# Reordering the input stream of a hybrid MLA and SSD layer: token halves for the first tile of u, a rope and dt tile summed earlier, one modulation term on ScalarE

## The chip, the core and the metric

The kernel runs on one core of a Trainium2 chip (trn2). The metric is the device time of one launch in microseconds. All inputs lie in HBM, and one launch computes one layer for one sequence of 1024 tokens with a model width of 1024.

## The reference

The layer modulates its input by a conditioning vector, projects it once, runs two branches on parts of the projection, and joins them. All of it is float32.

```python
mod = c @ w_ada + b_ada
shift, scale, gate = mod[:, :D], mod[:, D:2 * D], mod[:, 2 * D:]
u = x * (1.0 + scale[:, None, :]) + shift[:, None, :]
proj = u @ w_in
q_lat, kv_lat, z_attn, xbc, dt_raw, z_ssm = split_last(proj, IN_SPLITS)
o_attn = mla_branch(q_lat, kv_lat, ...) * silu(z_attn)
o_ssm = ssd_branch(xbc, dt_raw, z_ssm, ...)
mixed = concatenate([o_attn, o_ssm], -1) @ w_out
return layer_norm(ALPHA * x + gate[:, None, :] * mixed, ln_g, ln_b)
```

What matters here is the beginning: the sums `c @ w_ada` for shift and scale, u, and the first columns of `u @ w_in`: q_lat, kv_lat with its 64 rope columns, and the 16 columns of dt.

## The kernel before, in words

The program is written engine by engine (`block.sync`, `block.gpsimd`, `block.tensor`, `block.scalar`, `block.vector`), each with its own fixed order of instructions, and semaphores between them. Nothing is scheduled by a planner: the order in the code is the order on the engine.

Every float32 matmul is done as three matmuls on operands split into a high and a low part (`three`, lines 750 to 753): high by high, high by low, low by high. High parts are ScalarE copies (`wh`, `uh`), low parts are subtractions (`wl`, `ul`) on VectorE or GpSimd.

**The input stream** is the stretch up to the first full projection tile. It goes over k, the 8 blocks of 128 columns of x, and for each k

- SP loads two parts of w_ada for this k (`ada_columns`, tile `wada`, 4 buffers) and the columns of x (`x_columns`, tile `xin`). The first two weight tiles (`wraw`) are loaded between them, and the rope and dt columns (`wrx`, 64 and 16 columns) behind all of x.
- VectorE forms the modulation sums over the 8 rows of c that each partition holds (`two_sums`): two running sums, each a product and three products that add, then one addition (`acc`). It signals `ada_acc`.
- TensorE transposes 8 blocks of x (`x_transposes`, into banks 4 and 5, one set for all k) and sums `acc` over the partitions (`modulation`). The transposes of k+1 wait until ScalarE has read the set of k (`uf_ready`).
- ScalarE copies the two modulation columns (`modc`, line 1145), then applies them to the transposed x twice, as `uf` in float32 and as `uh`, the high part (line 1154).
- VectorE subtracts them (`u_low`, line 1499) into `ul` and signals `u_split`.
- TensorE adds 12 matmuls of 128x512 to four banks (`proj_mm`): two weight tiles p by two token halves n by the three of `three`.

u's last tile (k = 7) is already done in token halves. Behind it TensorE runs the rope and dt tile (`whx`, `wlx`): 48 matmuls, both halves, at one piece. `wlx` is formed on VectorE. Then comes `proj_tile(1, 3)`, the first tile of the steady stream; I call its first matmul **the start of tile 3**. From there on, tiles follow each other on TensorE, weight tiles being loaded, copied by ScalarE and split by GpSimd (`split_tile`) ahead of them.

```python
def x_transposes(k):
    pe.wait_ge(x_in[k], 16)
    if k >= 1:
        pe.wait_ge(uf_ready, k)
```

Of the kernel before, what the change touches and what calls it, by code (L numbers as in the profile page):

```python
# [65 lines left out]
RT = 4  # L66
RING = 4
# [13 lines left out]
def build_layer(nc, x, c, pos, w_ada, b_ada, w_in, qg, w_qb, kvg, w_kvb, conv_w, conv_b, dt_bias,  # L81
# [8 lines left out]
    with ctx:  # L90
# [136 lines left out]
        ada_acc = sem("ada_acc")  # L227
        xt_ready = sem("xt_ready")
# [149 lines left out]
        def _(sp):  # L378
# [32 lines left out]
            for k in range(2, KT):  # L411
                ada_columns(k)
                x_columns(k)
            sp.dma_start(wrx[:, :, 0:ROPE], w3[:, :, W_KV_ROPE:W_KV_ROPE + ROPE]).then_inc(w_extra_in, 16)
            sp.dma_start(wrx[:, :, ROPE:ROPE + 16], w3[:, :, W_DT:W_DT + 16]).then_inc(w_extra_in, 16)
# [230 lines left out]
        def _(pool):  # L646
# [18 lines left out]

            pool.wait_ge(small_in, 16 * 11)
# [82 lines left out]
        def _(pe):  # L749
# [41 lines left out]
            modulation(0)  # L791
            for k in range(KT):
# [16 lines left out]
            pe.wait_ge(w_split, 3)  # L809
            pe.wait_ge(uf_ready, KT + 1)  # L810
            for n in range(NHALF):
                for k in range(KT):
                    r = slice(n * HB, (n + 1) * HB)
                    mm = three(bk(4 + n), whx[:, k, :], wlx[:, k, :], uh[:, k, r], ul[:, k, r], k == 0, k == KT - 1)
                mm.then_inc(proj_ready, 1)
# [310 lines left out]
        def _(act):  # L1126
# [10 lines left out]

            act.wait_ge(w_in_sem[0], 16)
            act.activation(wh[:, 0], wraw[:, 0], ACT.Copy).then_inc(w_hi, 1)
            act.wait_ge(colv_ready, 1)  # L1140
            for k in range(KT):
# [5 lines left out]
                ch.link(m)  # L1147
                act.wait_ge(xt_ready, k + 1)
                if k >= 2:
                    act.wait_ge(u_split, k - 1)  # L1150

                for r in ((slice(0, S),) if k < KT - 1 else (slice(0, HB), slice(HB, S))):
                    for dst in (uf[:, k % 2, r], uh[:, k, r]):
                        m = act.activation(dst, bank[2][:].rearrange("p a b -> p (a b)")[:, r], ACT.Identity,
# [808 lines left out]
```

## Time and profile before

| what | value |
|---|---|
| time, median of 3 runs | 949.47 us (949.36 to 950.24) |
| the profiled execution's own time | 947.13 us |
| its span, first to last instruction | 945.3 us |
| TensorE matmuls (PE) busy | 899.8 us, 95% of the span |
| weight loads (PEld) busy | 747.7 us, 79% |
| VectorE (DVE) busy | 670.2 us, 71% |
| ScalarE (ACT) busy | 466.9 us, 49% |
| GpSimd (POOL) busy | 215.8 us, 23% |
| mean granted TensorE clock | 0.994 |

A profile is one execution. The timeline gives for each engine the start of an instruction, its length, the source line, what it writes and reads, and the idle time before it with the engine that ended it. Matmuls are pipelined: a row may say 0.39 us while the next one starts 0.23 us later, and the distance between starts is what counts for throughput. A line may be a helper's: 751 to 753 are the three matmuls of `three`, whoever calls it.

### The profile page before, as it was taken

The page shows a single profiled execution, that of the slowest core. Times are in us where ns is not written, and L with a number is a line of the kernel's source. Part 1 is how long each engine was busy: PE and PEld are TensorE (multiplying, and loading weights), DVE is VectorE, ACT ScalarE, POOL GpSimd, SP SyncE. Part 2 cuts the span into 40 slices and gives each one's busy share as a digit, 9 for nine tenths or more (in the row PEclk, how much of TensorE's full clock was granted, in tenths as well). Part 3 has the DMA queues.
Part 4 walks back from the last instruction along what each step waited for, and adds up shares of the span by engine and source line. Part 5 has one row for each costly group of instructions (what it writes and reads, how often), then busy time and mean ns, then how long its engine had stood idle before and what let it go on. Part 6 is the DMA issues. An engine that isn't in the chain of part 4 may idle for free.

```text
span 945.3 us, 13521 instructions
## 1 busy us (share of the span) xinstructions
PE 899.8 (95%) x4737; PEld 747.7 (79%) x4737; DVE 670.2 (71%) x1073; ACT 466.9 (49%) x730; POOL 215.8 (23%) x117
## 2 busy tenths in 40 slices
PE   4999999999999999999989999999999999999993
PEld 3778778888777788787768888888898788888882
DVE  6968599855687777776556766766676758467858
ACT  3654252434444554445457667666674844233422
POOL 1022221222212122121552223413324000002304
PEclk9999999999999999999999999999999999999997
DMA  9973205311144434445651412431432459534602
GB/s 299 315 271 103 54 22 178 92 44 45 42 137 133 133 89 137 129 133 135 187 168 37 145 61 89 144 110 37 145 103 89 179 189 407 168 114 162 228 1 89
DMA packets 110043, 126.25 MB, mean 134 GB/s; under 512 B 10646, under 2 KB 84599, under 8 KB 110007
## 3 DMA queue, kind: packets, MB, share of 16 engines
q1 hardware_dynamic: 109696, 125.21, 41.1%
q10 hardware_dynamic: 310, 0.57, 0.2%
q8 instruction: 21, 0.34, 0.1%
q14 instruction: 16, 0.12, 0.0%
HBM read 93.98 MB, written 27.85 MB: 129 GB/s over the span
## 4 chain that ended last, share of the span: by engine, by line
PE 80%; DVE 8%; ACT 4%; SPq 3%; DMA 2%; issue 2%; POOL 0%; DVEq 0%; ACTq 0%
PE bank L751 16%; PE bank L753 16%; PE bank L752 16%; PE bank L850 14%; PE bank L985 3%; PE bank L970 2%; PE bank L974 2%; PE bank L973 2%; PE bank L971 2%; PE bank L972 2%; SPq L402 1%; PE bank L901 1%; PE bank L867 1%; PE bank L869 1%; DVE dec L1639 1%
## 5 line engine op out<-in xcount | busy, mean ns | idle before, releaser
L663 POOL TENSOR_TENSOR wl<-wraw,wh 128x1024 fp32r<-128x1024 f32 x31 | 75.6, 2439 | 191.9 <-ACT wh L1171 191.9
L751 PE MATMUL bank<-uh,wh 128*128 128x512 f32 x272 | 108.2, 398 | 1.1 <-DVE ul L1499 1.0
L752 PE MATMUL bank<-ul,wh 128*128 128x512 f32 x272 | 106.4, 391 | 0.0
L753 PE MATMUL bank<-uh,wl 128*128 128x512 f32 x272 | 106.4, 391 | 0.0
L850 PE MATMUL bank<-uh,wh 128*128 128x512 f32 x256 | 102.9, 402 | 0.7 <-POOL wl L663 0.7
L850 PE MATMUL bank<-ul,wh 128*128 128x512 f32 x256 | 101.1, 395 | 0.0
L751 PE MATMUL bank<-owh,mxh 128*128 128x512 f32 x256 | 100.0, 391 | 0.0
L850 PE MATMUL bank<-uh,wl 128*128 128x512 f32 x256 | 99.9, 390 | 0.0
L753 PE MATMUL bank<-owh,mxl 128*128 128x512 f32 x256 | 99.6, 389 | 0.0
L752 PE MATMUL bank<-owl,mxh 128*128 128x512 f32 x256 | 99.6, 389 | 0.0
L1251 ACT ACTIVATE dec<-dec 128x512 f32<-128x512 f32 x32 | 20.2, 633 | 112.5 <-DVE dec L1639 112.5
L1784 DVE TENSOR_TENSOR owl<-owr,owh 128x1024 fp32r<-128x1024 f32 x32 | 41.0, 1281 | 40.8 <-ACT owh L1378 40.7
L1378 ACT ACTIVATE owh<-owr 128x1024 fp32r<-128x1024 f32 x32 | 33.9, 1058 | 62.0 <-PE bank L753 45.3
L1335 ACT ACTIVATE prob<-bank,small 128x1024 f32<-128x1024 f32 (+3 forms) x64 | 47.5, 742 | 34.2 <-DVE small L1742 33.9
L1755 DVE TENSOR_TENSOR ptl<-bank,pth 128x512 fp32r<-128x512 f32 (+1 forms) x96 | 50.2, 551 | 16.4 <-ACT pth L1354 15.9
L751 PEld LDWEIGHTS bank<-uh,wh 128*128 128x128 f32 x272 | 51.5, 189 | 12.8 <-DVE ul L1499 1.8
L752 PEld LDWEIGHTS bank<-ul,wh 128*128 128x128 f32 x272 | 51.5, 189 | 10.9 <-issue 0.5
L753 PEld LDWEIGHTS bank<-uh,wl 128*128 128x128 f32 x272 | 51.3, 189 | 10.7
L850 PEld LDWEIGHTS bank<-uh,wh 128*128 128x128 f32 x256 | 48.1, 188 | 12.8 <-issue 1.8
L850 PEld LDWEIGHTS bank<-ul,wh 128*128 128x128 f32 x256 | 48.1, 188 | 12.2 <-issue 2.9
L751 PEld LDWEIGHTS bank<-owh,mxh 128*128 128x128 f32 x256 | 48.1, 188 | 10.3 <-DVE mxl L1786 0.3
L753 PEld LDWEIGHTS bank<-owh,mxl 128*128 128x128 f32 x256 | 48.0, 188 | 10.1
(222 smaller groups left out, 2211.4 us busy)
## 6 DMA issues: line engine op xcount, KB each, us to landing
wraw<-in_w_in SPq DMA_DIRECT2D x33, 512.0 KB, 3.7
owr<-in_w_out SPq DMA_DIRECT2D x32, 512.0 KB, 4.4
wada<-in_w_ada SPq DMA_DIRECT2D x16, 512.0 KB, 6.0
dec<-acum_scratch SPq DMA_DIRECT2D x32, 256.0 KB, 3.7
proj_scratch<-ost SPq DMA_DIRECT2D x16, 512.0 KB, 4.8
xin<-in_x SPq DMA_DIRECT2D x8, 512.0 KB, 6.1
cx<-in_w_ada SPq DMA_DIRECT2D x1, 4096.0 KB, 16.7
ssm_scratch<-xd SPq DMA_DIRECT2D x8, 512.0 KB, 5.4
```

The costliest lines, as they stand in the source:

```text
L663: pool.tensor_tensor(wl[:, p], wraw[:, p], wh[:, p].bitcast(F32), ALU.subtract).then_inc(w_split, 1)
L751: pe.matmul(dst, ah, bh, start=start, stop=False)
L752: pe.matmul(dst, ah, bl, start=False, stop=False)
L753: return pe.matmul(dst, al, bh, start=False, stop=stop)
L850: mm = pe.matmul(bk(2 * p + n), a[:, p, k, :], b[:, k, n * HB:(n + 1) * HB], start=(k == 0 and q == 0), stop=(k == KT - 1 and q == 2))
L970: pe.matmul(d, qnh[:, q], knh[:, k], start=True, stop=False)
L985: mm = pe.transpose(bk(4 + n % 2)[:, (t - t0) * P:(t - t0 + 1) * P], prob[:, i % 2, t * P:(t + 1) * P], ident[:])
L1251: act.activation(dec[:, r, :], dec[:, r, :], ACT.Exp).then_inc(dec_ready, 1)
L1335: act.activation(prob[:, i % 2, 0:n], score_view(i), ACT.Exp, bias=small[:, 8 + i % 2:9 + i % 2], accum_out=small[:, 12 + i % 2:13 + i % 2 ...
L1378: act.activation(owh[q][:], owr[q][:], ACT.Copy).then_inc(e_hi, 1)
L1755: dve.tensor_tensor(ptl[:, t0:t0 + w, q], bk(4 + n % 2)[:, 0:w * P].rearrange("p (t q) -> p t q", q=P), pth[:, t0:t0 + w, q].bitcast(F32), ...
L1784: dve.tensor_tensor(owl[q][:], owr[q][:], owh[q][:].bitcast(F32), ALU.subtract).then_inc(e_split, 1)
```

## The change

It does four things, all in the input stream.

- **u's first tile in token halves.** ScalarE makes `uf` and `uh` of k = 0 for 512 tokens, then for the other 512. VectorE forms the two halves of `ul` inside its second modulation sum, behind the fourth of its seven products. TensorE runs the six matmuls of weight tile 0 with u's tile 0 ahead of the transposes of x's tile 1, and those of weight tile 1 behind the modulation of k = 1.
- **One term of each modulation sum on ScalarE** (`second`): the product with c's second row, which begins the odd running sum. VectorE waits for it (`second_term`) at the third of its seven products.
- **The rope and dt tile, first token half, during the loads.** Its weights are loaded behind x's tile 2, copied by ScalarE at k = 3, and split by GpSimd. TensorE sums it in bank 7 (`extra_mm`): 6 matmuls in each of k = 4, 5 and 6, 3 more before and 3 behind the last tile of u. The other half stays behind them, in bank 4.
- **SP's order at the end:** both last parts of w_ada, then both last tiles of x.

```diff
@@ block.sync
-            for k in range(2, KT):
+            for k in range(2, KT - 2):
                 ada_columns(k)
                 x_columns(k)
-            sp.dma_start(wrx[:, :, 0:ROPE], ...).then_inc(w_extra_in, 16)
-            sp.dma_start(wrx[:, :, ROPE:ROPE + 16], ...).then_inc(w_extra_in, 16)
+                if k == 2:
+                    sp.dma_start(wrx[:, :, 0:ROPE], ...).then_inc(w_extra_in, 16)
+                    sp.dma_start(wrx[:, :, ROPE:ROPE + 16], ...).then_inc(w_extra_in, 16)
+            for k in (KT - 2, KT - 1):
+                ada_columns(k)
+            for k in (KT - 2, KT - 1):
+                x_columns(k)
@@ block.gpsimd
+            pool.wait_ge(w_hi, 3)
+            pool.wait_ge(w_split, 2)
+            ch.link(pool.tensor_tensor(wlx[:, :, 0:ROPE], wrx[:, :, 0:ROPE], whx[:, :, 0:ROPE].bitcast(F32), ALU.subtract))
+            pool.tensor_tensor(dt_columns(wlx), ..., ALU.subtract).then_inc(w_split, 1)
@@ block.tensor
                 if k >= 1:
-                    pe.wait_ge(uf_ready, k)
+                    pe.wait_ge(uf_ready, k + 1)
...
+            def extra_mm(n, k):
+                r = slice(n * HB, (n + 1) * HB)
+                return three(bk(EXTRA_BANK[n]), whx[:, k, :], wlx[:, k, :], uh[:, k, r], ul[:, k, r], k == 0, k == KT - 1)
+
+            pe.wait_ge(w_split, 1)
+            for n in range(NHALF):
+                pe.wait_ge(u_split, n + 1)
+                proj_mm(0, n, 0, True, False)
+            extra = 0
             for k in range(KT):
                 if k + 1 < KT:
                     x_transposes(k + 1)
                     modulation(k + 1)
+                if k == 0:
+                    pe.wait_ge(w_split, 2)
+                    for n in range(NHALF):
+                        proj_mm(1, n, 0, True, False)
+                elif k < KT - 1:
+                    if k == 4:
+                        pe.wait_ge(w_split, 3)
+                        pe.wait_ge(colv_ready, 1)
+                    if k >= 4:
+                        for _ in range(2):
+                            extra_mm(0, extra)
+                            extra += 1
+                    pe.wait_ge(u_split, k + 2)
...
@@ block.scalar
+            def second(k):
+                act.wait_ge(ada_in[k % 4], 32 * (k // 4 + 1))
+                if k >= 2:
+                    act.wait_ge(ada_acc, k - 1)
+                act.activation(acc[:, k % 2, 1, :], wada[:, k % 4, 1, :], ACT.Copy, scale=ccol[:, 1:2]
+                               ).then_inc(second_term, 1)
...
+            act.wait_ge(c_in, 16)
+            second(0)
             act.wait_ge(w_in_sem[0], 16)
...
                 ch.link(m)
+                if 0 < k < KT - 1:
+                    second(k + 1)
                 act.wait_ge(xt_ready, k + 1)
...
+                    modulated(k, slice(0, HB))
+                    if k == 0:
+                        second(1)
+                    modulated(k, slice(HB, S))
...
-                if k == KT - 2:
+                if k == 3:
                     act.wait_ge(w_extra_in, 32)
@@ block.vector
-                for t in range(KT):
+                terms, before = (0, 2, 3, 4, 5, 6, 7), ch.n
+                for i, t in enumerate(terms):
...
+                        if t == 3:
+                            dve.wait_ge(second_term, k + 1)
...
+                    if k == 1 and t == 4:
+                        u_low_halves(0)
...
-            dve.wait_ge(w_hi, 3)
-            dve.tensor_tensor(wlx[:, :, 0:ROPE], ..., ALU.subtract)
-            dve.tensor_tensor(dt_columns(wlx), ..., ALU.subtract).then_inc(w_split, 1)
```

The order on three engines, before and now. The names in brackets are the semaphores that an instruction waits for. **ScalarE**, from its first instruction behind the small loads to u's second tile; before:

```order
L1139 ACT_TABLE_LOAD
L1139 ACTIVATE wh<-wraw 128x1024 [waits w_raw_in0]
L1145 ACTIVATE modc<-bank,colv 128x1 [waits mod_mm,colv_ready]
L1145 ACTIVATE modc<-bank,colv 128x1
L1154 ACTIVATE uf<-bank,modc 128x1024 [waits xt_ready,act_chain]
L1154 ACTIVATE uh<-bank,modc 128x1024
```

and now:

```order
L1173 ACT_TABLE_LOAD [waits ada_in0]
L1173 ACTIVATE acc<-wada,ccol 128x256 [waits c_in]
L1185 ACTIVATE wh<-wraw 128x1024 [waits w_raw_in0]
L1191 ACTIVATE modc<-bank,colv 128x1 [waits mod_mm,colv_ready]
L1191 ACTIVATE modc<-bank,colv 128x1
L1178 ACTIVATE uf<-bank,modc 128x512 [waits xt_ready,act_chain]
L1178 ACTIVATE uh<-bank,modc 128x512
L1173 ACTIVATE acc<-wada,ccol 128x256 [waits ada_in1]
L1178 ACTIVATE uf<-bank,modc 128x512
L1178 ACTIVATE uh<-bank,modc 128x512
```

The table load, which waited for nothing, now waits for the first part of w_ada, and a product stands between the two halves of u's first tile. From the second tile on, one such product (`acc<-wada,ccol`) stands between `modc` and `uf`:

```order
L1191 ACTIVATE modc<-bank,colv 128x1 [waits mod_mm]
L1191 ACTIVATE modc<-bank,colv 128x1
L1173 ACTIVATE acc<-wada,ccol 128x256 [waits ada_acc,ada_in3,act_chain]
L1178 ACTIVATE uf<-bank,modc 128x1024 [waits u_split,xt_ready]
L1178 ACTIVATE uh<-bank,modc 128x1024
```

**TensorE**, from the modulation of k = 0; before:

```order
L761 MATMUL bank<-ones,acc 128x1 [waits ada_acc]
L761 MATMUL bank<-ones,acc 128x1
L770 MATMUL bank<-ident,xin 128x128 [waits uf_ready,x_in1]
L770 MATMUL bank<-ident,xin 128x128 x7
L761 MATMUL bank<-ones,acc 128x1 [waits ada_acc]
L761 MATMUL bank<-ones,acc 128x1
L751 MATMUL bank<-uh,wh 128x512 [waits w_split,u_split]
```

and now:

```order
L773 MATMUL bank<-ones,acc 128x1 [waits ada_acc]
L773 MATMUL bank<-ones,acc 128x1
L763 MATMUL bank<-uh,wh 128x512 [waits u_split,w_split]
L764 MATMUL bank<-ul,wh 128x512
L765 MATMUL bank<-uh,wl 128x512
L763 MATMUL bank<-uh,wh 128x512 [waits u_split]
L764 MATMUL bank<-ul,wh 128x512
L765 MATMUL bank<-uh,wl 128x512
L782 MATMUL bank<-ident,xin 128x128 [waits uf_ready,x_in1]
L782 MATMUL bank<-ident,xin 128x128 x7
L773 MATMUL bank<-ones,acc 128x1 [waits ada_acc]
```

The transposes and the modulation of k = 1 now stand behind six matmuls that wait for both halves of u's first tile. **GpSimd**, behind its constants; before:

```order
L658 MEMSET cx 128x1024
L668 COPY dsk<-dsr 64x8 [waits small_in]
L668 COPY dsk<-dsr 64x8 [waits pool_chain]
L663 TENSOR_TENSOR wl<-wraw,wh 128x1024 [waits w_hi,w_split,pool_chain]
```

and now:

```order
L665 MEMSET cx 128x1024
L675 TENSOR_TENSOR wlx<-wrx,whx 128x8x64 [waits w_split,w_hi]
L676 TENSOR_TENSOR wlx<-wrx,whx 128x8x64 [waits pool_chain]
L680 COPY dsk<-dsr 64x8 [waits small_in]
L680 COPY dsk<-dsr 64x8 [waits pool_chain]
L670 TENSOR_TENSOR wl<-wraw,wh 128x1024 [waits w_hi,w_split,pool_chain]
```

The two subtractions that make `wlx` came over from VectorE and now run while the loop over k is under way.

## Rows read from the trace of the kernel before

**Rows 1.** The page: shares of the chain that ended last, by engine.

```profile
PE 80%; DVE 8%; ACT 4%; SPq 3%; DMA 2%; issue 2%; POOL 0%; DVEq 0%; ACTq 0%
```

**Rows 2.** Timeline of TensorE: start, length (us), line, tile, shape, count, idle before.

```profile
10.88 0.91 PE L761 MATMUL bank<-ones,acc 128*128 128x1 f32 x4
16.44 1.97 PE L770 MATMUL bank<-ident,xin 128*128 128x128 f32 x8 [4.66 <-DMA xin<-in_x]
18.20 0.85 PE L761 MATMUL bank<-ones,acc 128*128 128x1 f32 x4
18.92 0.77 PE L751 MATMUL bank<-uh,wh 128*128 128x512 f32 x1
...
21.62 0.52 PE L751 MATMUL bank<-uh,wh 128*128 128x512 f32 x1
...
27.44 1.06 PE L770 MATMUL bank<-ident,xin 128*128 128x128 f32 x8
28.34 0.50 PE L761 MATMUL bank<-ones,acc 128*128 128x1 f32 x4
28.71 0.48 PE L751 MATMUL bank<-uh,wh 128*128 128x512 f32 x1
...
36.12 1.06 PE L770 MATMUL bank<-ident,xin 128*128 128x128 f32 x8
...
53.58 0.40 PE L751 MATMUL bank<-uh,whx 128*128 128x512 f32 x1
...
64.47 0.39 PE L751 MATMUL bank<-uh,wh 128*128 128x512 f32 x1
```

**Rows 3.** Timeline of ScalarE, same columns.

```profile
3.28 1.28 ACT L1139 ACT_TABLE_LOAD   x1 [3.28 <-issue]
...
26.11 1.19 ACT L1154 ACTIVATE uh<-bank,modc 128x1024 fp32r<-128x1024 f32 x1
28.89 0.41 ACT L1145 ACTIVATE modc<-bank,colv 128x1 f32<-128x1 f32 x2 [1.59 <-PE bank L761]
...
30.44 1.20 ACT L1154 ACTIVATE uh<-bank,modc 128x1024 fp32r<-128x1024 f32 x1
...
46.33 0.63 ACT L1162 ACTIVATE whx<-wrx 128x512 fp32r<-128x512 f32 x1 [1.06 <-DMA wrx<-in_w_in]
46.86 0.61 ACT L1163 ACTIVATE whx<-wrx 128x512 fp32r<-128x512 f32 x1
...
48.49 0.77 ACT L1154 ACTIVATE uh<-bank,modc 128x512 fp32r<-128x512 f32 x1
```

**Rows 4.** Timeline of VectorE, same columns.

```profile
7.20 0.61 DVE L1508 TENSOR_SCALAR acc<-wada,ccol 128x256 f32<-128x256 f32 x2 [6.32 <-DMA wada<-in_w_ada]
7.73 2.46 DVE L1511 SCALAR_TENSOR_TENSOR acc<-wada,ccol,acc 128x256 f32<-128x256 f32 x6
10.23 0.42 DVE L1515 TENSOR_TENSOR acc<-acc 128x256 f32<-128x256 f32 x1
...
22.76 1.22 DVE L1499 TENSOR_TENSOR ul<-uf,uh 128x1024 fp32r<-128x1024 f32 x1
...
50.63 0.69 DVE L1499 TENSOR_TENSOR ul<-uf,uh 128x512 fp32r<-128x512 f32 x1 [0.65 <-ACT uh L1154]
...
109.99 1.22 DVE L1580 TENSOR_TENSOR gate_b<-gate_b,bank 128x1024 f32<-128x1024 f32 x1 [7.57 <-PE bank L825]
```

**Rows 5.** Timeline of SP's queue.

```profile
38.45 1.44 SPq L395 DMA_DIRECT2D xin<-in_x  x1
```

**Rows 6.** The page: one DMA issue, KB, us to landing.

```profile
xin<-in_x SPq DMA_DIRECT2D x8, 512.0 KB, 6.1
```

**Rows 7.** Timeline of all engines from 88 us: GpSimd beside VectorE.

```profile
88.05 2.40 POOL L663 TENSOR_TENSOR wl<-wraw,wh 128x1024 fp32r<-128x1024 f32 x1 [6.91 <-ACT wh L1171]
...
88.28 3.25 DVE L1573 TENSOR_TENSOR cx<-cx,csn 128x1024 f32<-128x1024 f32 x1
```

**Rows 8.** Busy time by stretch: length, then PE, PEld, DVE, ACT, POOL.

```profile
73.00:95.00 22.00, 22.00 (x99) 18.22 (x98) 18.18 (x18) 7.56 (x10) 5.57 (x2) 1.00 0.40 107
```

More of the change, by code:

```diff
@@ L66 @@
 RT = 4
+EXTRA_BANK = (7, 4)
 RING = 4
@@ L663, in split_tile @@
                 pool.tensor_tensor(wl[:, p], wraw[:, p], wh[:, p].bitcast(F32), ALU.subtract).then_inc(w_split, 1)
+            pool.wait_ge(w_hi, 3)
+            pool.wait_ge(w_split, 2)
+            ch.link(pool.tensor_tensor(wlx[:, :, 0:ROPE], wrx[:, :, 0:ROPE], whx[:, :, 0:ROPE].bitcast(F32), ALU.subtract))
+            pool.tensor_tensor(dt_columns(wlx), wrx[:, :, ROPE:ROPE + 16].unsqueeze(2).to_broadcast([P, KT, 4, 16]),
+                               dt_columns(whx).bitcast(F32), ALU.subtract).then_inc(w_split, 1)
             pool.wait_ge(small_in, 16 * 11)
@@ L807, in _ @@
                 proj_mm(1, n, KT - 1, False, True).then_inc(proj_ready, 1)
[L809 to L815, printed above, removed]
+            extra_mm(0, KT - 1).then_inc(proj_ready, 1)
+            pe.wait_ge(uf_ready, KT + 2)
+            for k in range(KT):
+                mm = extra_mm(1, k)
+            mm.then_inc(proj_ready, 1)
             proj_tile(1, 3)
@@ L1136, in _, with modulated @@
                 act.dma_start(dst, src).then_inc(vec_in, 16)
+            def second(k):
[4 more added lines that the diff above has]
+                               ).then_inc(second_term, 1)
+            def modulated(k, r):
+                for dst in (uf[:, k % 2, r], uh[:, k, r]):
+                    m = act.activation(dst, bank[2][:].rearrange("p a b -> p (a b)")[:, r], ACT.Identity,
+                                       bias=modc[:, k:k + 1], scale=modc[:, 8 + k:9 + k])
+                m.then_inc(uf_ready, 1)
+            act.wait_ge(c_in, 16)
+            second(0)
             act.wait_ge(w_in_sem[0], 16)
@@ L1147, in _ @@
                 ch.link(m)
+                if 0 < k < KT - 1:
+                    second(k + 1)
                 act.wait_ge(xt_ready, k + 1)
                 if k >= 2:
[L1150 to L1154, printed above, removed]
-                                           bias=modc[:, k:k + 1], scale=modc[:, 8 + k:9 + k])
-                    m.then_inc(uf_ready, 1)
+                    act.wait_ge(u_split, k)
+                if 0 < k < KT - 1:
+                    modulated(k, slice(0, S))
+                else:
+                    modulated(k, slice(0, HB))
+                    if k == 0:
+                        second(1)
+                    modulated(k, slice(HB, S))
                 if k == 0:
@@ L1531, in _ @@
                     dve.tensor_tensor(wl[:, k], wraw[:, k], wh[:, k].bitcast(F32), ALU.subtract).then_inc(w_split, 1)
-            dve.wait_ge(w_hi, 3)
-            dve.tensor_tensor(wlx[:, :, 0:ROPE], wrx[:, :, 0:ROPE], whx[:, :, 0:ROPE].bitcast(F32), ALU.subtract)
-            dve.tensor_tensor(dt_columns(wlx), wrx[:, :, ROPE:ROPE + 16].unsqueeze(2).to_broadcast([P, KT, 4, 16]),
-                              dt_columns(whx).bitcast(F32), ALU.subtract).then_inc(w_split, 1)
-            for n in range(NHALF):
-                u_low(KT - 1, slice(n * HB, (n + 1) * HB)).then_inc(u_split, 1)
+            u_low_halves(KT - 1)
             dve.wait_ge(pos_in, 16)
```

33 lines of the change are left out of this document (17 added, 16 removed).

## The prediction

> **What bounds the kernel now.** I read the page's chain first, then the busy time by stretch, then the timelines of the first 65 us engine by engine. The chain that ended last runs 80% of the span over TensorE [rows 1]. Between 73 and 95 us TensorE is busy for the whole stretch [rows 8], and I found no gap in its timeline from the start of tile 3 at 64.47 us [rows 2] to 108 us. So the question is when tile 3 starts. What VectorE does at 109.99 us waits for TensorE, after 7.57 us of idleness [rows 4], so a shift of tile 3 of less than that goes through to the end, in either direction. I carry it one to one.
>
> Before tile 3 the reader should see three stretches in TensorE's timeline [rows 2]. First, short work and a wait: the transposes of x's tile 1 start at 16.44 us, when the tile lands. Second, the loop over k, whose transposes follow each other in 4.3 us. Its chain is ScalarE's: `uh` starts at 26.11 us and lasts 1.19 us [rows 3], the next transposes start at 27.44 us, the modulation at 28.34 us, `modc` at 28.89 us, and the next `uh` at 30.44 us. That is 4.33 us around, and the 12 matmuls of a k fit in between. Third, 48 matmuls of the rope and dt tile at one piece from 53.58 to 64.47 us, 10.89 / 48 = 0.227 us each.
>
> How much waiting is in it? From the transposes of tile 5 at 36.12 us to tile 3 it takes 28.35 us. TensorE issues three sets of transposes (28.34 - 27.44 = 0.90 us) and of modulations (28.71 - 28.34 = 0.37 us), 3.8 us, and 96 matmuls, 21.8 us; with about 0.1 us at each of four changes of kind it is 26.0 us. So 2.35 us of this stretch is waiting, and that is what the early rope matmuls can fill.
>
> **The change, part by part**, each step in the profiled execution's times (947.13 us, 2.3 us under the median of the runs; the sum is a difference, which I apply to the median).
>
> *The start of ScalarE.* The table load ran at 3.28 us for 1.28 us, waiting for nothing [rows 3]; now it waits for the first weights, which VectorE gets at 7.20 us [rows 4]. So it ends at 8.5 us. The product behind it is not in the trace. A copy of 128x512 takes 0.63 us, and 512 more elements cost 1.20 - 0.77 = 0.43 us [rows 3], so 256 fewer leave 0.42 us, and since the next instruction starts 0.1 us early (46.33 + 0.63 against 46.86), it holds ScalarE 0.31 us. VectorE's third product waits for it till 8.95 us; five products of 2.46 / 6 = 0.41 us and the addition of 0.42 us end at 11.45 us, where they ended at 10.65 us. The modulation starts at 11.5 instead of 10.88 us [rows 2]: **0.6 us late**.
>
> *u's first tile.* Modulation 0.85 us, `modc` 0.45 us, then `uf` and `uh` of a half 0.68 + 0.77 us: the first half is there at 14.3 us, and behind the second product the other one at 16.0 us. VectorE subtracts halves in 0.69 us [rows 4], so TensorE can start its first six matmuls at 16.3 us. At the level it then has they took 21.62 - 18.92 = 2.70 us [rows 2]. The transposes of tile 1 therefore start at 19.0 instead of 16.44 us, **2.55 us late**; the six matmuls that would follow are done ahead, but nobody waits for those. Now 1.76 us to the modulation (18.20 - 16.44), 0.85 us for it, `modc` 0.45, a product 0.31, `uf` and `uh` 2.3 us: `uh` of k = 1 is there at 24.7 us, the transposes of tile 2 start at 24.8 us.
>
> *The loop, k = 2 to 4.* The product stands in the ring between `modc` and `uf`: 4.33 + 0.31 = 4.65 us. VectorE's gain (one product of about 0.27 us less) is not on that ring, and its third product now waits for ScalarE's. The transposes of tile 5 start at 24.8 + 3 x 4.65 = 38.75 us, against 36.12 us: **2.6 us late**.
>
> *From there TensorE is full:* six rope matmuls in each of k = 4, 5 and 6 make its round 0.90 + 0.37 + 18 x 0.227 = 5.4 us, more than the ring. Covered by them, all of the 2.35 us of waiting goes: 38.75 + 26.0 = 64.75 us, **0.3 us late**.
>
> *The loads.* The two `wrx` loads move ahead of five tiles of x. SP issued the last tile at 38.45 us [rows 5], so it landed near 44.55 us [rows 6]; `wrx` was there at 46.33 us [rows 3], 1.8 us later, which is its price in the stream. Tile 6 now stands one tile (1.5 us) before the end: 44.55 + 1.8 - 1.5 = 44.8 us. TensorE wants it at 38.75 + 5.4 + the GpSimd term below, 45.4 us. I cost it at nothing; if the queue takes the loads as issued (3.3 us more) it is 1 us.
>
> *GpSimd makes `wlx`* from about 35.2 us on (`uh` of k = 3 at 24.7 + 2 x 4.65 = 34.0 us, then two copies of 0.53 and 0.61 us), beside VectorE's sum for k = 5. The nearest row: a subtraction of 128x1024 took GpSimd 2.40 us, and a VectorE instruction of usually 1.22 us that started in it took 3.25 us [rows 7], 2.03 us lost of the 2.17 us that they overlapped. The two new ones are half as large, 2 x 1.2 us, and VectorE loses 0.93 x 2.4 = 2.25 us. It has 0.7 us to spare there (the sum would end at 39.0 us, the transposes of tile 5 at 39.65 us). The modulation waits 1.55 us, and the rope matmuls stand behind it. Ends: nothing, if they fall into VectorE's gaps, and twice 2.4 us less 0.7, 4.1 us, if the short runs of the dt columns double the time. I take **1.3 us**, near the row, because VectorE has hardly a gap there. The Trainium skill (SBUF — State Buffer, Who interferes with whom) says that the two engines share a port as an exclusive lock, held by whichever starts first. The row agrees where GpSimd is first. By that rule GpSimd waits too whenever VectorE is first, so the term would lie between 0 and 1.55 us.
>
> *Sum:* 0.3 + 1.3 = **1.6 us later: 949.5 + 1.6 = 951.1 us**, 0.17%. A measurement of this kernel can tell about 0.2% (1.9 us) from no change; so I forecast no change that can be told, close to the slower edge.
>
> **The rivals.**
> 1. *Slower: GpSimd's subtractions take double*, as priced: 0.3 + 4.1 = 4.4 us, 953.9 us; from 1.4 us each it is told from no change. For it: the dt view reads 16 columns four times over. Against: GpSimd's time in the row goes by elements, and the two together have as many as it.
> 2. *Slower: TensorE's clock rises later.* The rows show the lower of its two levels (1.2 against 2.4 GHz) up to 21.6 us, with 5.2 us of work since the idle 4.66 us [rows 2], though the profile's granted clock says 1.00. Now TensorE idles from about 22.5 to 24.8 us. If the next round still has the lower level, its transposes, modulation and first matmuls take 1.2 to 2 us more: 952.7 us. The Trainium skill (TensorE: Matmul & The Clock Gate, Part 1) says that the lower level is the idle default and that the moment of the rise varies between runs; nothing here shows when it will fall.
> 3. *VectorE and GpSimd miss each other:* only 0.3 to 0.7 us, 950.0 us.
> 4. *Faster: TensorE has its higher level as soon as its first six matmuls run.* They, the transposes and the modulation of tile 1 would take half as long: 1.35 + 0.88 + 0.36 = 2.6 us, which takes back the whole delay of tile 5, and the 2.35 us stay saved: 947.1 us, if GpSimd costs nothing too. Against: after an idle stretch of 4.66 us like the one that stands there now, the rows show the lower level; and tile 6 would have to land by 42.8 us.
> 5. *It doesn't do what it says:* the ScalarE term relieves VectorE of nothing, since VectorE waits for it. That is in my sum.
>
> **How the numbers follow.** Forecast 0.42 (its own range 950.3 to 951.8 us; 0.06 of it over the edge), rival 1 0.20, rival 2 0.16, rival 3 0.16, rival 4 0.06. Faster 0.06; same 0.36 + 0.16 = 0.52; slower 0.20 + 0.16 + 0.06 = 0.42. The range from 949.0 to 953.2 us leaves out rival 4 and the outer part of rival 1.
>
> **What would show it.** Right: ScalarE's table load near 7.2 us; the transposes of tile 1 at 19.0, of tile 2 at 24.8, of tile 5 at 38.7 us; 4.65 us per round; VectorE instructions stretched around 35 to 38 us and the modulation of k = 5 late; no wait of TensorE behind 41 us; tile 3 at 66.1 us. Wrong: tile 3 before 63 us, transposes of tile 5 before 37 us, TensorE waiting for tile 6 of x or for u's last tile, or a shift of tile 3 that doesn't arrive at the end.

## The result and the profile after

| what | before | after |
|---|---|---|
| time, median of 11 runs each, same chip | 949.71 us | 952.83 us |
| ratio after to before, 95% interval | | 1.0028 (1.0018 to 1.0038) |
| the profiled execution's own time | 947.13 us | 952.99 us |
| its span | 945.3 us | 951.2 us |
| PE / PEld busy | 899.8 / 747.7 us | 903.8 / 750.5 us |
| DVE / ACT / POOL busy | 670.2 / 466.9 / 215.8 us | 668.3 / 470.5 / 221.4 us |
| mean granted clock | 0.994 | 0.989 |

The change makes the kernel slower. The medians are 3.1 us apart; the ratio of 1.0028 makes it 2.7 us (1.7 to 3.6 us). I had forecast 1.6 us, too little to be told from no change. The time lies in the range; the side is the forecast's, the size is 1.7 to 2 times the forecast.

TensorE's timeline of the changed kernel, with the columns of [rows 2]. L782 are the transposes of a tile of x, L773 the modulation, L763 the first of three matmuls:

```profile
16.68 0.77 PE L763 MATMUL bank<-uh,wh 128*128 128x512 f32 x1 [4.05 <-DVE ul L1548]
...
19.38 1.91 PE L782 MATMUL bank<-ident,xin 128*128 128x128 f32 x8
21.08 0.74 PE L773 MATMUL bank<-ones,acc 128*128 128x1 f32 x4
...
25.15 1.07 PE L782 MATMUL bank<-ident,xin 128*128 128x128 f32 x8 [1.85 <-ACT uh L1178]
...
30.57 1.07 PE L782 MATMUL bank<-ident,xin 128*128 128x128 f32 x8 [0.98 <-ACT uh L1178]
...
35.33 1.06 PE L782 MATMUL bank<-ident,xin 128*128 128x128 f32 x8
...
40.48 1.06 PE L782 MATMUL bank<-ident,xin 128*128 128x128 f32 x8 [0.53 <-ACT uh L1178]
42.17 0.61 PE L773 MATMUL bank<-ones,acc 128*128 128x1 f32 x4 [0.63 <-DVE acc L1573]
...
47.02 1.09 PE L782 MATMUL bank<-ident,xin 128*128 128x128 f32 x8
...
67.47 0.39 PE L763 MATMUL bank<-uh,wh 128*128 128x512 f32 x1
```

Tile 3 starts at 67.47 us instead of 64.47 us [rows 2], 3.0 us late, and behind 42.17 us TensorE waits for nothing. The shift goes through: VectorE's row that stood at 109.99 us [rows 4] is now

```profile
112.99 1.22 DVE L1633 TENSOR_TENSOR gate_b<-gate_b,bank 128x1024 f32<-128x1024 f32 x1 [7.57 <-PE bank L855]
```

3.0 us later with the same idleness. So the loss that was measured is the start of tile 3. Some 0.3 us of its 3.0 us belong to this execution and not to the change: the first tile of x, issued at 2.64 us in both, lets its transposes start at 9.28 us here and at 8.98 us in the kernel before, and anywhere from 8.61 to 9.64 us in the fourteen profiles of this document. The two profiles differ by 2.9 us more, for a reason far behind: between 475 and 485 us TensorE waits for VectorE's `dec`, and its clock then fell in this execution, not in that of before (the last columns are granted clock, DMA share, GB/s; first the changed kernel, then the kernel before):

```profile
475.00:480.00 5.00, 3.58 (x32) 2.78 (x32) 3.16 (x11) 3.64 (x5) 2.34 (x2) 0.55 0.08 32
480.00:485.00 5.00, 4.72 (x11) 3.78 (x12) 0.68 (x2) 1.87 (x3) 3.86 (x2) 0.50 0.65 215
```

```profile
475.00:480.00 5.00, 4.43 (x29) 3.54 (x26) 1.71 (x3) 3.63 (x5) 5.00 (x3) 1.00 0.28 91
```

The clock fell at 475 to 480 us also with the ScalarE term alone, the halves alone and x ahead of the weights (0.50 to 0.53), whose times below are those of the kernel before, so I don't count it to the change. The profile of before also lies under all eleven of its timed runs (948.23 us and up), so I compare profiles by the start of tile 3, and kernels by their ratios.

Where do the 3.0 us come from? The chain of waits of the changed kernel in order of time (start, us, what) answers for the stretch before 42 us:

```profile
7.20 1.28 ACT L1173
8.50 0.52 ACT acc L1173
...
25.39 0.82 SPq L404
26.25 1.45 SPq L404
27.74 1.44 SPq L397
29.22 1.61 SPq L404
30.87 6.69 DMA wada<-in_w_ada
37.59 0.61 DVE acc L1561
38.22 3.45 DVE acc L1567 x6
41.70 0.44 DVE acc L1573
```

From 25 us on the chain is not ScalarE's ring but the stream of loads: SP's queue (L404 issues w_ada, L397 x), then a tile of `wada` that lands at 37.56 us. SP is not held there by VectorE: before it loads w_ada of k = 4 it waits only for the sum of k = 0, which was done at 11.6 us. I had costed the loads at nothing. SP's queue, first in the kernel before (tiles 4 and 6 of x), then in the changed one (the two `wrx` loads, tile 4 of x, the last two tiles of w_ada, tiles 6 and 7 of x):

```profile
23.87 1.66 SPq L395 DMA_DIRECT2D xin<-in_x  x1
...
33.03 1.44 SPq L395 DMA_DIRECT2D xin<-in_x  x1
```

```profile
16.76 1.47 SPq L417 DMA_DIRECT2D wrx<-in_w_in  x1
18.27 1.45 SPq L418 DMA_DIRECT2D wrx<-in_w_in  x1
...
27.74 1.44 SPq L397 DMA_DIRECT2D xin<-in_x  x1
...
34.09 6.75 SPq L404 DMA_DIRECT2D wada<-in_w_ada  x4
40.88 3.07 SPq L397 DMA_DIRECT2D xin<-in_x  x2
```

Tile 4 is issued 3.9 us later, tile 6, which now also stands behind the last two tiles of w_ada, 7.85 us later. Its transposes start at 47.02 us, 6.1 us after the issue, the usual time to landing [rows 6].

### The profile page after: what moved, and what is told of

The parts are those of the page before. It is cut to its first block, busy times and chain, and to the rows that moved or that the text cites. A ratio compares the mean times of both kernels' runs of the same rounds, so it can differ in the third digit from the quotient of the medians.

```text
span 951.2 us, 13531 instructions
## 1 busy us (share of the span) xinstructions
PE 903.8 (95%) x4737; PEld 750.5 (79%) x4737; DVE 668.3 (70%) x1064; ACT 470.5 (49%) x740; POOL 221.4 (23%) x119
## 4 chain that ended last, share of the span: by engine, by line
PE 83%; DVE 9%; ACT 3%; DMA 2%; issue 1%; SPq 1%; POOL 0%; DVEq 0%; ACTq 0%
PE bank L763 17%; PE bank L765 17%; PE bank L764 17%; PE bank L880 14%; PE bank L1015 3%; PE bank L1000 2%; PE bank L1004 2%; PE bank L1003 2%; PE bank L1001 2%; PE bank L1002 2%; PE bank L897 1%; PE bank L931 1%; DMA wada<-in_w_ada 1%; PE bank L899 1%; DVE dec L1692 1%
## 5 line engine op out<-in xcount | busy, mean ns | idle before, releaser
L763 PE MATMUL bank<-uh,wh 128*128 128x512 f32 x272 | 107.7, 396 | 4.5 <-DVE ul L1548 4.5
L763 PE MATMUL bank<-owh,mxh 128*128 128x512 f32 x256 | 100.1, 391 | 0.0
L763 PEld LDWEIGHTS bank<-uh,wh 128*128 128x128 f32 x272 | 51.3, 189 | 15.7 <-issue 4.6
L763 PEld LDWEIGHTS bank<-owh,mxh 128*128 128x128 f32 x256 | 48.1, 188 | 10.1 <-DVE mxl L1839 0.3
```

What stands on the lines that cost most here:

```text
L763: pe.matmul(dst, ah, bh, start=start, stop=False)
```

## The experiments

Each kernel was timed beside the kernel before on the same chip. "x4" and "x6" are the issues of these tiles of x, T2, T5 and T6 the transposes of tiles 2, 5 and 6, all in us of one profiled execution; the ratio is to the kernel before.

| kernel | x4 | x6 | T2 | T5 | T6 | tile 3 | ratio (95%) |
|---|---|---|---|---|---|---|---|
| before | 23.87 | 33.03 | 23.14 | 36.12 | 40.55 | 64.47 | 1 |
| changed | 27.74 | 40.88 | 25.15 | 40.48 | 47.02 | 67.47 | 1.0028 (1.0018, 1.0038) |
| changed, no ScalarE term | 27.07 | 40.17 | 23.12 | 40.37 | 46.48 | 66.93 | 1.0026 (1.0013, 1.0040) |
| changed, first tile whole | 25.89 | 39.16 | 23.43 | 38.18 | 45.19 | 65.66 | 1.0015 (0.9998, 1.0033) |
| changed, no rope part | 24.17 | 33.34 | 25.20 | 39.41 | 44.14 | 67.39 | 1.0028 (1.0014, 1.0042) |
| before + rope part | 27.07 | 41.27 | 22.72 | 41.52 | 47.65 | 68.12 | 1.0042 (1.0027, 1.0057) |
| before + order of loads | 27.79 | 40.58 | 22.89 | 42.01 | 46.58 | 69.45 | 1.0064 (1.0041, 1.0086) |
| before + ScalarE term | 24.20 | 33.36 | 23.04 | 37.22 | 41.95 | 65.22 | 1.0003 (0.9990, 1.0015) |
| before + halves | 24.91 | 34.07 | 24.30 | 37.33 | 41.84 | 65.57 | 1.0001 (0.9988, 1.0014) |
| changed, loads later | 23.80 | 39.25 | 25.02 | 39.22 | 45.19 | 67.00 | 1.0044 (1.0029, 1.0060) |
| changed, wlx on VectorE | 27.34 | 40.97 | 24.52 | 39.79 | 46.99 | 67.47 | 1.0028 (1.0012, 1.0045) |
| before + dt load early | 26.92 | 40.37 | 23.83 | 38.84 | 47.24 | 73.06 | 1.0046 (1.0029, 1.0064) |
| before + loads + filler | 26.61 | 40.24 | 23.15 | 38.69 | 46.40 | 69.27 | 1.0062 (1.0045, 1.0080) |
| before, x ahead of weights | 23.52 | 32.68 | 22.78 | 35.77 | 40.21 | 64.33 | 0.9990 (0.9975, 1.0006) |

### One part of three taken away, and the rope part alone

The ScalarE term taken out; VectorE has its 8 products again:

```diff
-            act.wait_ge(c_in, 16)
-            second(0)
...
-                if 0 < k < KT - 1:
-                    second(k + 1)
...
-                    if k == 0:
-                        second(1)
```

> Theory S (the stream): what sets the start of tile 3 in the changed kernel is that the two wrx loads stand ahead of five tiles of the modulation's weights, so that the sum for k = 3 starts at 27.7 us waiting for its weights, whatever ran before; then the sum for k = 5 beside GpSimd. Theory R (the ring): it is the late first tile and the product between modc and uf, 0.41 us in each round. With the product back on VectorE: S expects the sum for k = 3 still to start near 27.7 us behind its weights, tile 3 at 67.0 to 67.6 us and a time within 0.5 us of the changed kernel's 952.8 us. R expects an early table load (0.4 us) and four rounds shorter by 0.41 us: transposes of tile 5 about 2 us earlier than 40.48 us, 950.8 us.

T2 comes 2.0 us earlier and T5 0.1 us, and the time is the same. As S said, the gain is lost to the stream: TensorE waits for tile 3 of x and then for the sum for k = 3, which itself waited for its weights until 26.98 us, earlier than S said:

```profile
28.51 1.09 PE L781 MATMUL bank<-ident,xin 128*128 128x128 f32 x8 [1.13 <-DMA xin<-in_x]
30.48 0.61 PE L772 MATMUL bank<-ones,acc 128*128 128x1 f32 x4 [0.88 <-DVE acc L1555]
```

Neither theory had what came next: TensorE's clock fell to its lower level (granted clock 0.50 from 33 to 36 us), and eight matmuls took 3.4 instead of 1.8 us. So T5 alone does not speak against R. Tile 3 is 0.5 us earlier than in the changed kernel, and 0.4 us of that are the first tile of x (8.90 against 9.28 us).

The first tile in one piece:

```diff
-            for n in range(NHALF):
-                pe.wait_ge(u_split, n + 1)
-                proj_mm(0, n, 0, True, False)
...
-                if 0 < k < KT - 1:
+                if k < KT - 1:
                     modulated(k, slice(0, S))
                 else:
                     modulated(k, slice(0, HB))
-                    if k == 0:
-                        second(1)
...
```

> The first tile of u in one piece again, transposes of tile 1 ahead of the first twelve matmuls; the ScalarE term and the early rope matmuls stay. R: the transposes of tile 1 start at 16.7 us instead of 19.38 us, so everything behind them is 2.55 us earlier: 950.3 us. S: the gain is lost at k = 3, whose sum still starts near 27.7 us behind its weights: tile 3 at 67.0 to 67.6 us, within 0.5 us of 952.8 us.

Neither: 1.2 us of the loss is left in this profile, and the ratio can be told neither from 1 nor from the changed kernel's. Of the 1.8 us that tile 3 gained, 0.65 us are the first tile of x (8.63 against 9.28 us). What is new is what ends TensorE's wait at tile 6, and that the issue of this tile came 1.7 us earlier here, at 39.16 us:

```profile
45.19 1.09 PE L782 MATMUL bank<-ident,xin 128*128 128x128 f32 x8 [0.23 <-DMA xin<-in_x]
```

The kernel before with the rope part alone, that is with the whole new order of the loads, `wlx` on GpSimd and the early matmuls:

```diff
+                if k == 2:
+                    sp.dma_start(wrx[:, :, 0:ROPE], ...)
+                    sp.dma_start(wrx[:, :, ROPE:ROPE + 16], ...)
...
+                    if k >= 4:
+                        for _ in range(2):
+                            extra_mm(0, extra)
...
```

> The kernel before with the rope part alone (loads moved, wlx on GpSimd, 24 rope matmuls early). R: the first tile and the ring are the old ones, the 2.35 us of waiting are filled, GpSimd costs 1.3 us: 949.7 - 1.05 = 948.7 us. S: the loads alone push the sum for k = 3 from 23.95 to about 27.5 us and bring nearly the whole loss: tile 3 at 66.5 to 67.5 us, 951.9 to 952.8 us.

4.0 us slower by the ratio (2.6 to 5.4 us): the part that was to fill TensorE's waits costs alone no less than with the two others (2.7 us; the intervals overlap). R has the wrong sign. S has the right one, but tile 3 comes 0.6 us behind the end of its range; it did not have the clock, which fell here too (0.67 and 0.76 in the stretches from 30 to 36 us), behind waits of 1.26, 0.30 and 0.53 us.

The changed kernel without the rope part, the same lines taken out and SP's old order restored:

```diff
-                if k == 2:
-                    sp.dma_start(wrx[:, :, 0:ROPE], ...)
-                    sp.dma_start(wrx[:, :, ROPE:ROPE + 16], ...)
...
-                    if k >= 4:
-                        for _ in range(2):
-                            extra_mm(0, extra)
...
```

> The changed kernel with the rope part undone (halves of the first tile and the ScalarE term stay). R: transposes of tile 1 2.7 us late, four rounds longer by 0.41 us, nothing filled: transposes of tile 5 at about 39.7 us, tile 3 at 67.8 us or later, 953 us. S: the same lateness at tile 5, but the sums for k = 5 to 7, which waited for their weights or VectorE in the kernel before, are no later than there, so about 1.5 us of it is taken back: tile 3 near 66.3 us, 951.5 us.

The rounds last 4.73 us (T5 39.41, T6 44.14), tile 3 comes at 67.39 us: nearer to R. Only 0.4 of the 3.3 us by which T5 is late is taken back. So the halves and the term together cost 2.7 us by the ratio and the rope part alone 4.0 us, but all three 2.7 us: these costs are not independent, one is paid while the other is waited for. With T5 at 39.41 us and TensorE full behind it (26.0 us in the prediction's sum), tile 3 would come at 65.4 us, an estimate: the early matmuls should have given back 2.0 us, and with their loads they gave back nothing.

### Each part alone

The order of the loads alone, that is the `block.sync` part of the change and nothing else:

```diff
-            for k in range(2, KT):
+            for k in range(2, KT - 2):
                 ada_columns(k)
                 x_columns(k)
+                if k == 2:
+                    sp.dma_start(wrx[:, :, 0:ROPE], ...)
+                    sp.dma_start(wrx[:, :, ROPE:ROPE + 16], ...)
+            for k in (KT - 2, KT - 1):
+                ada_columns(k)
+            for k in (KT - 2, KT - 1):
+                x_columns(k)
...
```

> The kernel before with the order of the loads alone changed; the rope matmuls, wlx and the rest stay where they were. Theory P (price of the loads): the two wrx loads hold the stream up by about 4 us (in the changed kernel the issue of tile 4 of x moved from 23.87 to 27.74 us), so the sum for k = 3 starts at about 26.5 us instead of 23.95 us behind its weights, and later sums too: tile 3 at 66.5 to 67.5 us, 2 to 3 us later. Theory H (hidden): the stream has slack, the loads move at no price, as I had costed them: tile 3 at 64.5 us, same time.

The order of the loads alone costs 6.1 us by the ratio (3.9 to 8.2 us), more than the whole change (1.7 to 3.6 us). TensorE's timeline of this kernel:

```profile
29.24 1.09 PE L775 MATMUL bank<-ident,xin 128*128 128x128 f32 x8 [1.54 <-DMA xin<-in_x]
...
31.23 1.02 PE L766 MATMUL bank<-ones,acc 128*128 128x1 f32 x4 [0.90 <-DVE acc L1520]
32.36 0.80 PE L756 MATMUL bank<-uh,wh 128*128 128x512 f32 x1
...
37.64 1.09 PE L775 MATMUL bank<-ident,xin 128*128 128x128 f32 x8
```

It waits 1.54 us for tile 3 of x and 0.90 us for the modulation's weights, and then runs twelve matmuls at the clock's lower level: 5.28 us from 32.36 to 37.64 us, where 12 x 0.227 = 2.7 us are usual. P named the direction, not the clock. At tile 6 it waits for the load once more (46.58 us, 6.0 us behind the issue).

This edit holds two things: the early `wrx` loads, and the last two tiles of w_ada ahead of the last two of x. Tile 5 of x is issued 4.0 us late (32.61 against 28.57 us), tile 6, behind both, 7.55 us. No run has the one without the other, so what each costs at tile 3 stays open.

The ScalarE term alone:

```diff
+                if k < KT - 1:
+                    second(k + 1)
...
```

> The kernel before with the ScalarE term alone. The ring should last 4.74 us a round instead of 4.34 us, transposes of tile 5 at 37.4 us (36.12 us before). If every round's 0.4 us goes through to the end, six rounds make 2.4 us. If VectorE and the weights bound rounds 5 to 7 anyway (the kernel before waits 0.17, 0.29, 0.53 and 0.25 us for them there), only about 0.9 us arrives: tile 3 at 65.3 us.

As expected in the second case: T5 1.1 us late, tile 3 0.75 us (0.3 us of it the first tile of x, 9.28 against 8.98 us), no difference that the times can tell.

The halves alone:

```diff
+            pe.wait_ge(w_split, 1)
+            for n in range(NHALF):
+                pe.wait_ge(u_split, n + 1)
+                proj_mm(0, n, 0, True, False)
...
```

> The kernel before with the first tile in halves alone. My step (transposes of tile 1 late by 2.55 us, carried on to tile 5): tile 3 at 67 us, 2.5 us slower. The rival from the run without the ScalarE term, where the transposes of tile 2 came at 23.12 us, as in the kernel before (23.14 us): the six matmuls ahead of transposes 1 are six fewer behind them, and the lateness is gone by tile 2: tile 3 at 64.2 to 64.8 us, no change.

No change in the times. In this execution the first tile of x landed 0.66 us later than before (9.64 against 8.98 us), so of 1.1 us at tile 3 some 0.45 us belong to the halves.

### The loads later, and wlx on VectorE

The loads two tiles later:

```diff
-                if k == 2:
+                if k == 4:
                     sp.dma_start(wrx[:, :, 0:ROPE], ...)
...
-                    if k >= 4:
-                        for _ in range(2):
+                    if k >= 5:
+                        for _ in range(3):
                             extra_mm(0, extra)
```

> The changed kernel with the two wrx loads two tiles later in the stream (behind tile 4 of x instead of tile 2), the copies to whx behind tile 4, the rope matmuls three pieces each in rounds 5 and 6. Theory P: the sums for k = 3 and 4 no longer wait for weights, the price falls on rounds in which rope matmuls stand ready: transposes of tile 5 at 39.4 to 40.2 us instead of 40.48 us, tile 3 at 66.0 to 66.8 us, about 1 us faster than the changed kernel. Theory H: no difference from the changed kernel's 67.5 us.

Tile 5's transposes come at 39.22 us, as P said, and TensorE then waits for tile 6:

```profile
45.19 1.09 PE L782 MATMUL bank<-ident,xin 128*128 128x128 f32 x8 [1.51 <-DMA xin<-in_x]
```

Tile 6 of x stands behind the last weights whatever is done ahead of it. Its transposes start 1.8 us earlier here than in the changed kernel, but the six rope matmuls that stood ahead of it there (6 x 0.227 = 1.4 us) now stand behind it, and 0.5 us is left at tile 3. The time is not better than the changed kernel's; its ratio is even above what tile 3 gives (2.5 us, 0.26%), and why stays open.

The subtractions on VectorE, ahead of the sum for k = 5:

```diff
+                if k == 5:
+                    dve.wait_ge(w_hi, 3)
+                    dve.tensor_tensor(wlx[:, :, 0:ROPE], ..., ALU.subtract)
+                    dve.tensor_tensor(dt_columns(wlx), ..., ALU.subtract).then_inc(w_split, 1)
                 dve.wait_ge(ada_in[k % 4], 32 * (k // 4 + 1))
...
```

> The changed kernel with wlx back on VectorE, ahead of the sum for k = 5. In the changed kernel's trace the sum for k = 5 beside GpSimd took 1.2 us longer and the modulation of tile 5 waited 0.63 us for it. If GpSimd is what costs there (my step: 1.3 us), VectorE now needs 1.3 us for wlx before a sum of the usual length, ending at about 41.4 instead of 42.1 us: no wait or a short one, tile 3 at 66.8 to 67.3 us, at most 0.6 us faster than the changed kernel. If the two subtractions cost VectorE the same on either engine: no difference, tile 3 at 67.5 us.

The time is the changed kernel's, but not for the reason that the second case gave. Without GpSimd beside it the modulation of tile 5 came at 41.10 instead of 42.17 us, and TensorE handed the 1.07 us back at tile 6:

```profile
41.10 0.61 PE L768 MATMUL bank<-ones,acc 128*128 128x1 f32 x4 [0.24 <-DVE acc L1568]
...
46.99 1.09 PE L777 MATMUL bank<-ident,xin 128*128 128x128 f32 x8 [1.06 <-DMA xin<-in_x]
```

This run settles it for the changed kernel. There TensorE arrives at tile 6 when the tile lands, without a wait that shows; whoever arrives earlier waits. The other runs agree: in all nine kernels with SP's new order at the end the transposes of tile 6 start 5.9 to 6.9 us behind its issue, about the time to landing, in the five with the old order 7.5 to 10.8 us. Behind T6 TensorE is full: from T6 to tile 3 it takes 20.45 to 20.48 us in all five kernels with the same rope matmuls there (changed, no term, first tile whole, before + rope part, wlx on VectorE).

### What the small loads cost, and the clock

As "order of loads", but the load of the 64 rope columns moved to the end:

```diff
-                    sp.dma_start(wrx[:, :, 0:ROPE], ...)
                     sp.dma_start(wrx[:, :, ROPE:ROPE + 16], ...)
```

> As the run with the order of the loads alone changed, but only the dt load (16 columns, rows of 64 bytes) goes early; the rope load (64 columns, rows of 256 bytes) stays at the end. Both have 1024 rows. If a load's price in the stream goes by its rows, this one holds the stream up by half of 3.9 us: tile 4 of x issued at about 25.8 us, the sum for k = 3 at about 25.5 us, tile 3 at 65 to 66.5 us. If it goes by bytes (64 of 320), it is 0.8 us: tile 4 issued at 24.7 us, tile 3 at 64.5 to 65.2 us.

Both cases missed. The dt load alone, 64 KB, moves the issue of tile 4 by 3.05 us (26.92 against 23.87 us), most of what both do (2.7 to 3.9 us in six kernels, 2.0 us in the one with the first tile whole); so the price goes neither by rows nor by bytes. Tile 3 comes at 73.06 us, far behind both: the sums run earlier than with both loads, and TensorE then waits 3.14 us for tile 6 and starts it at the clock's lower level:

```profile
47.24 1.97 PE L775 MATMUL bank<-ident,xin 128*128 128x128 f32 x8 [3.14 <-DMA xin<-in_x]
```

From there to the transposes of tile 7 it takes 7.34 us, and 4.36 us in the kernel with the order of the loads alone; with T6 0.66 us later, that is the whole 3.6 us by which its tile 3 is behind that kernel's. The 8.6 us at tile 3 are 4.4 us in the ratio. Between the two profiles, which both keep their clock at 1.00 from 475 to 485 us, 8.0 us of them arrive (955.14 against 947.13 us); why the ratio shows less stays open.

As "order of loads", with ten matmuls whose results nothing reads:

```diff
+                if k == 2:
+                    filler(5)
...
                     x_transposes(k + 1)
+                    if k == 2:
+                        filler(5)
                     modulation(k + 1)
```

> As the run with the order of the loads alone changed, with ten matmuls of no use on TensorE where it waited (five ahead of the transposes of tile 3, five ahead of their modulation; they write a bank that nothing reads). Theory C (clock): a good half of that run's loss came from TensorE's clock, which fell to its lower level at about 31 us after waits of 1.54 and 0.90 us: with the waits filled it stays at 1.00, the transposes of tile 4 start near 35.2 us instead of 37.64 us, and tile 3 starts at 66.4 to 67.2 us instead of 69.2 us. Theory W (waits alone): the clock has no share; the same 69.2 us, or later by what the ten matmuls overrun.

C is right where it was tried: the transposes of tile 4 start at 33.84 instead of 37.64 us. But the next sums find their weights late again, TensorE waits 0.90 and 0.53 us around 41 us, and the clock falls one round later (granted clock is the third number from the end, of the kernel with loads alone, then with filler):

```profile
33.00:36.00 3.00, 3.00 (x9) 2.35 (x8) 2.96 (x8) 2.02 (x2) 0.00 (x0) 0.50 1.07 319
```

```profile
33.00:36.00 3.00, 2.58 (x18) 2.06 (x17) 2.58 (x5) 1.38 (x4) 0.00 (x0) 1.00 1.09 323
...
42.00:45.00 3.00, 3.00 (x9) 2.32 (x10) 2.96 (x9) 2.07 (x2) 0.00 (x0) 0.56 1.13 336
```

At the end 0.2 us is left of it, as W said. Both kernels start tile 6 about as it lands, at 46.58 and 46.40 us, 6.0 and 6.2 us behind its issue, so what the filler gave back ahead of tile 6 is lost there. The late stream is the cause. The clock's fall follows from its waits: ahead of tile 6 its cost is taken up there, behind tile 6, as in the run with the dt load alone, it reaches tile 3.

### A try at a faster kernel

The kernel before with tile 1 of x ahead of the second weight tile, and the copies to `whx` and `wlx` moved behind the last tile of u:

```diff
-            sp.dma_start(wraw[:, 1], w3[:, :, P:2 * P]).then_inc(w_in_sem[1], 16)
             x_columns(1)
+            sp.dma_start(wraw[:, 1], w3[:, :, P:2 * P]).then_inc(w_in_sem[1], 16)
...
```

> A try at a faster kernel: the kernel before with tile 1 of x ahead of the second weight tile in the stream, and the copies to whx and wlx behind the last tile of u, so that no load or copy of the rope part stands ahead of u. Tile 1 of x lands 1.45 us earlier, the modulation of tile 2 comes about 1.0 us earlier, most of it is lost again to VectorE and the stream by tile 6; without whx in the way the last tile of u comes 0.4 us earlier. Tile 3 at 63.7 to 64.2 us, 0.3 to 0.8 us faster than the kernel before, too little to be told by the times.

The transposes of tile 1 start 1.84 us earlier (of which 0.37 us are the first tile's landing, at 8.61 us), those of tile 2 0.36 us, and the start of tile 3 is 0.14 us earlier, less than that landing. A gain of 0.3 to 0.8 us was hoped for; the ratio of 0.9990 (0.9975 to 1.0006) can't be told from 1. The wait that takes it is again the stream's: VectorE's sum for k = 6 stands 1.04 us for its weights, and TensorE behind it:

```profile
41.82 0.61 PE L761 MATMUL bank<-ones,acc 128*128 128x1 f32 x4 [0.58 <-DVE acc L1514]
```

None of the kernels is faster than the one before by more than can be told.

## The prediction step by step: right in kind, half the size

**The start of ScalarE: right.** The table load stands behind the first weights, the product takes 0.51 us instead of my 0.42 us, VectorE's sum goes on at 9.04 us (I had 8.95):

```profile
7.20 1.28 ACT L1173 ACT_TABLE_LOAD   x1 [7.20 <-DMA wada<-in_w_ada]
8.50 0.51 ACT L1173 ACTIVATE acc<-wada,ccol 128x256 f32<-128x256 f32 x1
...
22.30 0.51 ACT L1173 ACTIVATE acc<-wada,ccol 128x256 f32<-128x256 f32 x1
...
27.73 0.51 ACT L1173 ACTIVATE acc<-wada,ccol 128x256 f32<-128x256 f32 x1 [0.72 <-ACT modc L1191]
...
37.63 0.51 ACT L1173 ACTIVATE acc<-wada,ccol 128x256 f32<-128x256 f32 x1 [0.44 <-ACT modc L1191]
```

**u's first tile: right in the changed kernel** (19.38 against 19.0 us, tile 2 at 25.15 against 24.8 us), though alone the halves cost nothing that can be measured.

**The ring: right in kind, 0.1 us a round too short.** A round without late weights lasts 4.73 us (changed, no rope part), not 4.65, since the product holds ScalarE 0.42 us, not 0.31. What I did not have is that ScalarE's product needs the next weights: it waited 0.72 us at 27.73 us and 0.44 us at 37.63 us in the rows above, for the same tiles as VectorE's sums. The three rounds from tile 2 to tile 5 took 15.33 us; I had 13.95. Of the 1.4 us, 0.25 us are the ring and the rest the loads.

**The loads: the step that failed.** "I cost it at nothing", since tile 6 of x would land at 44.8 us: it landed near 47 us. The place in the queue was right, the price of the two loads was not: I had 1.8 us, taken from the end of the stream where nothing is queued behind them, and in the middle they cost 3.9 us (tile 4 is issued that much later, and so is the last tile, at 42.3 instead of 38.45 us). 44.8 us and the missing 2.1 us are 46.9 us. The other mistake was looking for the wait at x's tile 6 alone, when every tile of w_ada behind the loads is late too. The bound of 1 us that I gave for it is about what the weights cost before tile 5 (1.1 us); beyond it, tile 6 leaves no way to make it good.

**GpSimd beside VectorE: right in kind, 1.3 us forecast, 0.63 us of waiting measured**, and worth nothing, since tile 6 takes it up (wlx on VectorE). So 1.3 of the 1.6 us that I forecast stood for something that does not move tile 3, and the loads that do move it stood at nothing: that the forecast has the right side is in part luck. VectorE's sum for k = 5 and GpSimd's subtractions:

```profile
37.59 0.60 DVE L1561 TENSOR_SCALAR acc<-wada,ccol 128x256 f32<-128x256 f32 x1 [0.70 <-DMA wada<-in_w_ada]
38.22 3.44 DVE L1567 SCALAR_TENSOR_TENSOR acc<-wada,ccol,acc 128x256 f32<-128x256 f32 x6
```

```profile
36.31 1.72 POOL L675 TENSOR_TENSOR wlx<-wrx,whx 128x512 fp32r<-128x512 f32 x1 [32.63 <-ACT whx L1212]
38.11 1.29 POOL L676 TENSOR_TENSOR wlx<-wrx,whx 128x512 fp32r<-128x512 f32 x1
```

Six products took 3.44 instead of 2.46 us [rows 4], the first one 0.60 instead of 0.35 us in the other rounds: 1.2 us lost in 3.0 us of GpSimd, of which 1.7 us lie beside this sum (I had 2.25 us lost). Rival 1 (double the time on GpSimd) is out: the dt view takes no longer than the plain one. The Trainium skill (SBUF — State Buffer, Who interferes with whom) has both engines wait, by who is first; the trace agrees, GpSimd's first one, begun during a VectorE subtraction, being the longer.

**TensorE full from there: right.** From T6 to tile 3 it takes 20.45 us instead of 23.92 us: 3.47 us less, of which six rope matmuls already done ahead of T6 are 6 x 0.227 = 1.4 us and filled waits 2.1 us (I had 2.35 from tile 5 on). Against it T6 is 6.47 us late. 6.47 - 3.47 = 3.0 us.

**The rivals.** Rival 2, the clock, did not happen in the changed kernel (matmuls of 0.39 us from 22 us on); that the time is close to the 952.7 us that it gave is chance. A fall of the clock further on did happen in five neighbours: no ScalarE term, before + rope part, before + order of loads, dt load early, and the filler. All five have a load of `wrx` behind tile 2 and no ScalarE term; the three kernels with both (changed, first tile whole, wlx on VectorE) keep 1.00. The term, which I counted as pure loss, goes with fewer waits for the loads: around tile 3 TensorE waits 0.98 and 0.21 us in the changed kernel, and 1.13, 0.88 and 0.53 us without the term. The filler shows that the clock stays up where waits are filled; that the shorter waits did it in the changed kernel is argued, not shown. Rivals 3 and 4 did not occur, and rival 5 is seen: VectorE stood 0.92 us for the product in the first sum and 2.14 us in the third.

## What to carry to other kernels

When a load moves forward in a queue, price it for everything queued behind, by the issue times of the tiles behind it, and not by what it costs at the end of the queue. If parts of a change each cost alone what they cost together, look for one arrival that all of them meet: the edit that removes a wait and gets the same microseconds back one instruction later, as a wait for a transfer, names it. Filling an engine's waits pays only if the filler's own inputs cost no time in the stream that made it wait.

## What the runs showed of the hardware

A load of 64 KB in rows of 64 bytes, amid loads of 512 KB in rows of 512 bytes, cost the stream about 3 us where each of its neighbours takes 1.5 us (the run with the dt load alone, issue of tile 4 at 26.92 instead of 23.87 us). The effect of such loads lasts longer than they do. The changed kernel's stretches, with both `wrx` loads, show it (last column GB/s); the kernel before has 347 in all of them up to 30 us:

```profile
15.00:18.00 3.00, 1.32 (x3) 1.15 (x4) 2.95 (x7) 2.30 (x4) 0.00 (x0) 1.00 1.12 339
...
21.00:24.00 3.00, 2.29 (x12) 1.71 (x10) 1.15 (x3) 2.11 (x5) 0.00 (x0) 1.00 0.93 218
24.00:27.00 3.00, 1.84 (x14) 1.74 (x15) 2.48 (x5) 1.41 (x3) 0.00 (x0) 1.00 1.04 305
27.00:30.00 3.00, 2.59 (x12) 1.79 (x10) 2.29 (x6) 2.28 (x4) 0.00 (x0) 1.00 0.87 247
```

The `wrx` loads were issued at 16.76 and 18.27 us and landed 5.0 and 4.3 us later, yet at 27 to 30 us the stream moves only 247 GB/s. The Trainium skill (DMA: Bandwidth & Descriptors, Specifications) asks for 512 bytes or more per transfer for the full rate. The trace agrees for the loads themselves (218 GB/s at 21 to 24 us, where they land); it doesn't explain the slower stretch behind them, and no run here shows what does. The price also varies, from 26.61 to 27.79 us for the issue of tile 4 in seven profiles with early loads behind tile 2, and 25.89 us in an eighth; the start of the stream accounts for a part (tile 2 of x was issued between 14.63 and 15.56 us), what sets the rest stays open.
